# One-layer hybrid block with a top-4-of-32 expert FFN: the last two expert pairs written out of the loop

## The edit

The loop over bodies ends one body earlier on each engine, and pairs 14 and 15 are written out behind it. Pair 15 no longer chooses slots, gathers rows or adds biases for a following pair. Its chunks from 8 on come as single chunks, chunks 14 and 15 row by row, and chunks 22 and 23 first with their left columns and then the right ones row by row; the loop's odd pairs, which had their last four chunks in halves and rows, now have them in 2 MB units. In pair 15 x goes into the output's banks through matmuls with the identity, and the final norm reads those banks, one tile of 128 tokens after the other. The gain is spread during pair 15's gate product and copied to SBUF. The core of the diff:

```diff
+LAST = BODIES - 1
...
+        normfb = work[:, 3072:4096]
+        xn = (work[:, 4096:5120], work[:, 5120:6144])
+        final = ((6, 7), (2, 3))
...
-        def row_by_row(q):
-            return q >= 2 * CPP - 2
...
-                    if row_by_row(CPP * i + g + 2):
-                        for e in range(2):
-                            fill_half(p, i, g + e, src)
-                        fill_rows(p, i, g + 2, src)
-                        continue
...
+            def load_last():
+                p, i = PAIRS - 1, 1
+                def src(j, rows):
+                    return chunk(p, j, rows)
+                def piece(j, r, cols, name):
+                    sp.dma_start(ring[:, slot_of(i, j), r, cols],
+                                 src(j, ROWS)[:, r, cols]).then_inc(sem(name), 16)
+                def second(j):
+                    freed(p, j, False)
+                    sp.dma_start(ring[:, slot_of(i, j)].rearrange("p r n -> p (r n)"),
+                                 src(j, ROWS).rearrange("p r n -> p (r n)")).then_inc(sem(f"second_half{slot_of(i, j)}"), 16)
+                for g in (0, 4):
+                    for e in range(2):
+                        fill_unit(p, i, g + e, src)
+                for g in (8, 12, 16, 20):
+                    for e in range(2):
+                        fill_half(p, i, g + e, src)
+                    for e in range(2):
+                        if g in (8, 16):
+                            second(g + 2 + e)
+                    if g == 12:
+                        for r in range(ROWS):
+                            for e in range(2):
+                                if r == 0:
+                                    freed(p, 14 + e, False)
+                                piece(14 + e, r, slice(0, D), f"up_row{r}_{e}")
+                for e in range(2):
+                    freed(p, 22 + e, False)
+                    sp.dma_start(ring[:, slot_of(i, 22 + e), :, 0:HALF],
+                                 src(22 + e, ROWS)[:, :, 0:HALF]).then_inc(sem(f"down_left{e}"), 16)
+                for r in range(ROWS):
+                    for e in range(2):
+                        piece(22 + e, r, slice(HALF, D), f"down_right{r}_{e}")
+            with sp.Fori(1, LAST) as n:
                 for i in range(2):
                     load_pair(n, i, n * 2 + i)
+            load(PAIRS - 2, 0, lambda j, rows: chunk(PAIRS - 2, j, rows))
+            load_last()
...
-            for t in range(T):
-                for nh in range(NH):
-                    r = slice(nh * HALF, (nh + 1) * HALF)
-                    sp.wait_ge(sem("out_ready"), T * t + nh + 1)
-                    sp.dma_start(out_dram[:, t, r], x[:, t, r]).then_inc(sem("out_sent"), 16)
-            sp.wait_ge(sem("out_sent"), 16 * T * NH)
+            sp.wait_ge(sem("out_ready"), NH)
+            sp.dma_start(out_dram[:, 0, :], xn[0]).then_inc(sem("out_sent"), 16)
+            sp.wait_ge(sem("out_ready"), NH + 1)
+            sp.dma_start(out_dram[:, 1, 0:HALF], xn[1][:, 0:HALF]).then_inc(sem("out_sent"), 16)
+            sp.wait_ge(sem("out_sent"), 16 * 3)
...
+                if last:
+                    aside_used(act, 3)
+                    for nh in range(NH):
+                        act.wait_ge(sem("normf_wide"), nh + 1)
+                        act.copy(normfb[:, nh * HALF:(nh + 1) * HALF], bank[4 + nh][:]).then_inc(sem("normf_copied"), 1)
...
-            with act.Fori(0, BODIES) as n:
+            with act.Fori(0, LAST) as n:
+            pair_steps(LAST, 0, PAIRS - 2)
+            pair_steps(LAST, 1, PAIRS - 1, True)
+            act.wait_ge(ring_read, AHEAD + FRONT + PAIRS * CPP)
+            act.copy(yy[:, HALF:D], bank[5][:]).then_inc(sem("y1_ready"), 1)
+            aside_used(act, 4)
...
+            for t in range(T):
+                for nh in range(NH):
+                    act.wait_ge(sem("combined"), AHEAD + PAIRS * 4 - 2 * T + NH * t + nh + 1)
+                    act.activation((spare, sg)[t][:, nh * HALF:(nh + 1) * HALF], bank[final[nh][t]][:], ACT.Square,
+                                   accum_out=ssc[:, NH * t + nh:NH * t + nh + 1]).then_inc(sem("normf_sum"), 1)
+            act.wait_ge(sem("normf_rstd"), T)
+            act.wait_ge(sem("scaled"), 2 * T)
+            act.activation(xn[1][:, HALF:D], xn[1][:, HALF:D], ACT.Copy,
+                           scale=rstdc[:, 1:2]).then_inc(sem("right_ready"), 1)
+            act.wait_ge(sem("right_ready"), 1)
+            act.dma_start(out_dram[:, 1, HALF:D], xn[1][:, HALF:D]).then_inc(sem("out_sent"), 16)
...
+                    rowwise = last and j == 14
                     for e in range(2):
                         if rowwise:
-                            pe.wait_ge(sem(f"last_row0_{e}"), n * 16 + 16)
-                        else:
-                            pe.wait_ge(landed[slot_of(i, j + e) // 2], landed_at(n, i, j + e))
+                            pe.wait_ge(sem(f"up_row0_{e}"), 16)
+                            continue
...
+            def last_down(n, i):
+                p = PAIRS - 1
+                def operand(h):
+                    pe.wait_ge(sem("actT_ready"), p * 2 + h + 1)
+                def x_of(t):
+                    pe.wait_ge(sem("up_read"), p * 2 + 2)
+                    add_x(t, 1, True, False)
+                product(n, i, 2, 4, actT, operand, {1: lambda: x_of(0), 2: lambda: x_of(1)}, True, (0, 1, 2))
+                for e in range(2):
+                    pe.wait_ge(sem(f"down_left{e}"), 16)
+                for c in (6, 7):
+                    part(i, 2, 3, 4, actT, 0, c)
+                for c in (6, 7):
+                    for e in range(2):
+                        pe.wait_ge(sem(f"down_right{c % ROWS}_{e}"), 16)
+                    part(i, 2, 3, 4, actT, 1, c)
+                for t in range(T):
+                    for nh in range(NH):
+                        pe.wait_ge(sem(f"y{nh}_ready"), PAIRS)
+                        mm(bank[final[nh][t]][:], gtT[:, t * P:(t + 1) * P], yy[:, nh * HALF:(nh + 1) * HALF],
+                           False, True).then_inc(sem("combined"), 1)
+            def add_x(t, nh, first, last):
+                return mm(bank[final[nh][t]][:], ident, x[:, t, nh * HALF:(nh + 1) * HALF], first, last)
+            def spread_gain():
+                pe.wait_ge(sem("added"), ADDED + PAIRS * 4 - 4)
+                pe.wait_ge(sem("normf_in"), 32)
+                for nh in range(NH):
+                    mm(bank[4 + nh][:], ones[nh * E:nh * E + 1, :], bias[nh * E:nh * E + 1, HALF:D],
+                       True, True).then_inc(sem("normf_wide"), 1)
+            def left_x():
+                for t in range(T):
+                    add_x(t, 0, True, False)
+            def next_rows(p):
+                pe.wait_ge(sem("pick_ready"), p + 2)
+                pe.wait_ge(sem("added"), ADDED + p * 4)
+                gather()
...
+                product(n, i, 0, 0, xsT[i], lambda h: pe.wait_ge(sem("xs_ready"), p * 2 + h + 1),
+                        {2: spread_gain} if last else {})
...
-                product(n, i, 1, 2, xsT[i], lambda h: None, {2: gates_turned})
-                next_rows()
+                product(n, i, 1, 2, xsT[i], lambda h: None,
+                        {0: left_x, 2: gates_turned} if last else {2: gates_turned}, last)
+                if not last:
+                    next_rows(p)
+                if last:
+                    pe.wait_ge(sem("normf_copied"), NH)
+                    last_down(n, i)
+                    return
...
-                pe.wait_ge(sem("added"), ADDED + PASSES * PAIRS * 4 - T)
-            pe.wait_ge(sem("normf_in"), 32)
-            pe.wait_ge(sem("added"), ADDED + PAIRS * 4 - T)
-            for nh in range(NH):
-                mm(bank[6 + nh][:], ones[nh * E:nh * E + 1, :], bias[nh * E:nh * E + 1, HALF:D],
-                   True, True).then_inc(sem("normf_wide"), 1)
...
-                choose(p, i, pair)
+                if not last:
+                    choose(p, i, pair)
...
+                if last:
+                    return
...
+            def widened(t, nh):
+                r = slice(nh * HALF, (nh + 1) * HALF)
+                return dve.tensor_tensor(xn[t][:, r], bank[final[nh][t]][:], normfb[:, r], ALU.mult)
...
-            dve.wait_ge(sem("added"), ADDED + PAIRS * 4)
-            for t in range(T):
-                mean_of_halves(msc, ssc, t, "normf", T * (NH - 1) + t + 1)
-            for t in range(T):
+                dve.wait_ge(sem("resummed"), 2 * T)
+            for t in range(T):
+                dve.wait_ge(sem("normf_sum"), NH * t + 1)
+                widened(t, 0).then_inc(sem("scaled"), 1)
+                dve.wait_ge(sem("normf_sum"), NH * t + 2)
+                seq(dve.tensor_tensor(ssc[:, NH * t:NH * t + 1], ssc[:, NH * t:NH * t + 1],
+                                      ssc[:, NH * t + 1:NH * t + 2], ALU.add))
```

(123 more changed lines are left out.)

## The program it belongs to

```python
def moe(h, w_r, b_r, w_g, b_g, w_u, b_u, w_d, b_d):       # 256 tokens, 32 experts, top 4, D = D_FF = 1024, float32
    ...
    def expert_block(args):
        xb, e = args
        gt = jnp.minimum(xb @ w_g[e] + b_g[e], SWIGLU_LIMIT)
        up = jnp.clip(xb @ w_u[e] + b_u[e], -SWIGLU_LIMIT, SWIGLU_LIMIT)
        act = (up + 1.0) * (gt * jax.nn.sigmoid(SWIGLU_ALPHA * gt))
        return act @ w_d[e] + b_d[e]
    ...
def reference(...):
    ...                                                    # HGRN2 heads, pooling heads, projection, residual
    x = x + moe(h, w_router, b_router, w_gate, b_gate, w_up, b_up, w_down, b_down)
    return x * lax.rsqrt(jnp.mean(x * x, axis=-1, keepdims=True) + 1e-6) * norm_f_g
```

## The kernel as it stood

| | |
|---|---|
| median of 3 runs | 1061.63 us (1061.5 to 1061.93) |
| profiled execution | 1061.17 us, span 1059.3 us |
| TensorE (PE) busy | 975.7 us, 92% |
| TensorE weight loads (PEld) | 427.8 us, 40% |
| VectorE (DVE) busy | 258.1 us, 24% |
| ScalarE (ACT) busy | 104.0 us, 10% |
| GpSimd (POOL) busy | 16.5 us, 2% |
| DMA | 421.07 MB, mean 398 GB/s |
| chain that ended last | PE 61%, DMA 35% |

### One profiled run, no edit

How to read it: one execution, slowest core, us unless ns; L and a number is a source line. 1 busy time by engine, 2 the same in 40 slices (tenths; PEclk the granted TensorE clock), 3 DMA queues, 4 the chain that set the end, 5 groups by cost and what they waited for, 6 DMA issues and landing times.

```text
span 1059.3 us, 12363 instructions
## 1 busy us (share of the span) xinstructions
PE 975.7 (92%) x4992; PEld 427.8 (40%) x4992; DVE 258.1 (24%) x504; ACT 104.0 (10%) x160; POOL 16.5 (2%) x25
## 2 busy tenths in 40 slices
PE   8999999999999898998989898988989898988987
PEld 7675544343434342433324242424333242424332
DVE  2564332222122122212112112212121121222122
ACT  2432310001000000001000100001000100010001
POOL 1000000100000000000000000000000000000000
PEclk9999999999999999999999999999999999999999
DMA  9972789999999999999999999999999999999993
GB/s 317 405 302 97 282 300 421 415 419 428 428 429 421 430 428 428 425 427 430 428 428 424 428 429 429 424 428 428 429 425 428 428 428 428 424 428 429 429 423 123
DMA packets 47832, 421.07 MB, mean 398 GB/s; under 512 B 7490, under 2 KB 10434, under 8 KB 22084
## 3 DMA queue, kind: packets, MB, share of 16 engines
q1 hardware_dynamic: 41712, 414.20, 93.5%
q10 hardware_dynamic: 6100, 6.59, 2.0%
HBM read 419.73 MB, written 1.05 MB: 397 GB/s over the span
## 4 chain that ended last, share of the span: by engine, by line
PE 61%; DMA 35%; ACT 1%; issue 1%; DVE 1%; SPq 0%; DVEq 0%
PE bank L544 60%; DMA ring<-in_w_up 35%; ACT work L516 1%; PE bank L834 1%; DMA x<-in_x 0%; PE bank L553 0%; SPq L320 0%; PE bank L820 0%; DVE x L1204 0%; DVE work L897 0%; DVEq L79 0%; ACT work L410 0%; PE bank L683 0%; DVE work L1113 0%; DVE x L1183 0%
## 5 line engine op out<-in xcount | busy, mean ns | idle before, releaser
L544 PE MATMUL bank<-ring,work 128*64 128x512 f32 (+1 forms) x3200 | 745.5, 601 | 71.5 <-DMA ring<-in_w_up 49.5
L544 PEld LDWEIGHTS bank<-ring,work 128*64 128x64 f32 (+1 forms) x3200 | 256.7, 140 | 528.2 <-issue 528.0
L544 PE MATMUL bank<-work 128*32 128x32 f32 (+4 forms) x624 | 75.1, 299 | 2.7 <-POOL work L374 1.8
L1151 DVE TENSOR_SCALAR work<-bank 128x512 f32<-128x512 f32 x32 | 22.1, 692 | 212.1 <-PE bank L544 212.1
L1177 DVE COPY work<-bank 128x512 f32<-128x512 f32 x16 | 11.1, 691 | 253.1 <-PE bank L544 253.1
L544 PEld LDWEIGHTS bank<-work,hn 128*128 128x128 f32 x544 | 62.0, 192 | 13.7 <-issue 13.0
L544 PE MATMUL bank<-work,hn 128*128 128x128 f32 x544 | 65.2, 278 | 0.0
L544 PEld LDWEIGHTS bank<-work 128*32 128x32 f32 (+3 forms) x624 | 37.0, 138 | 43.4 <-issue 41.3
L1183 DVE TENSOR_TENSOR x<-bank,x 128x512 f32<-128x512 f32 x64 | 44.2, 691 | 11.8 <-PE bank L544 11.8
L1166 DVE TENSOR_SCALAR work<-bank 128x512 f32<-128x512 f32 x32 | 22.1, 691 | 86.4 <-PE bank L544 86.4
L544 PE MATMUL bank<-work,ring 128*128 128x256 f32 x192 | 42.1, 380 | 0.0
(11 more groups left out here) (133 smaller groups left out, 242.3 us busy)
## 6 DMA issues: line engine op xcount, KB each, us to landing
ring<-in_w_gate SPq DMA_DIRECT2D x60, 2048.0 KB, 27.2
ring<-in_w_up SPq DMA_DIRECT2D x60, 2048.0 KB, 26.4
ring<-in_w_down SPq DMA_DIRECT2D x42, 2048.0 KB, 26.9
ring<-in_w_down SPq DMA_DIRECT2D x24, 1024.0 KB, 25.6
ring<-in_w_down SPq DMA_DIRECT2D x32, 512.0 KB, 28.8
ring<-in_w_in SPq DMA_DIRECT2D x4, 2048.0 KB, 21.8
ring<-in_w_up SPq DMA_DIRECT2D x8, 1024.0 KB, 10.1
ring<-in_w_gate SPq DMA_DIRECT2D x7, 1024.0 KB, 11.0
```

The lines of the kernel that those rows point to most:

```text
L544: return pe.matmul(o, l, r, start=first, stop=last)
L1151: dve.tensor_scalar(by_row(gt, h), in_rows(bank[h][:]), LIMIT, None, ALU.min)\
```

## Measured

New time over old: 0.9932, so faster.

The changed kernel took 1054.75 us, median of 5 runs (1053.36 to 1056.82); the kernel before took 1061.51 us in the same comparison. The ratio is 0.9932, 95% interval 0.9921 to 0.9944: about 7 us faster. The forecast was 1053.7 us, 1051.0 to 1057.3 us. Among the runs of the kernel before that the experiments are compared with, one took 5733.6 us; it is in none of the ratios.

A forecast was written before the change was run, and what follows sets the result against it. The prediction had the weight stream bound the loop, and up's data landing, then TensorE and the norm, bound pair 15's end. Loop 1.5 + last product 4.4 + finish 2.5 = 8.4 us, less about 0.5, gave 1053.7 us (1051.0 to 1057.3).

The forecast's parts named there:

- the odd pairs' row transfers cost about 1.5 us in all: Loop: the weight stream dips about once per body; seven dips go, each 1% of a 26.5 us slice, worth about 1.5 us.
- up ends 3 us earlier: Pair 15: up's waits of 2.60 and 2.34 us close, two identity products (1.7 us) come in, 3 us earlier.
- of the gather's 3.84 us 2.1 us are gained: Pair 15, before down: the gather goes, but activations on VectorE take part of that time, so 2.1 us is left.
- the down product takes 0.7 us more: Pair 15's down product: it gives up its bias rows and gets two identity products, 0.7 us later.
- the weight stream stops setting the end: Pair 15: last bytes land near 1038, while TensorE works through down from 1032.11 to 1047.21 without waiting for data.
- the finish takes 9.6 us: After the last product: no additions, squares read banks, tile 0 scaled while tile 1 is squared; 12.1 to 9.6, 2.5 us saved.
- about 0.5 us lost to unrolled code and small transfers: Whole kernel: fetching unrolled code and small transfers takes back about 0.5 us of the 8.4 us sum.

The follow-up runs named there:

- the second trace: The changed kernel run once more with no edit: 1053.74 us, ratio 0.9919 to the kernel before.

## Review

### Why the kernel got faster, and where the prediction held

**The main cause** is pair 15, where no later pair can hide a delay. In the trace of the changed kernel TensorE goes from the second half of gate to the end of the down product in 42.6 us against 46.6 us before, and this is 4.0 of the 6.3 us between the two spans. Two things make it: the up product no longer waits 2.60 and 2.34 us for 2 MB transfers, and the gather (3.84 us) is gone. It works only because the down weights come in small pieces too. With up's chunks alone back in 2 MB transfers the kernel took 1057.6 us instead of 1053.74 on the same chip; with down's chunks alone in 2 MB transfers its ratio to the kernel before rose from 0.9919 to 0.9975, which takes back 5.9 of some 8.6 us. The parts do not add up: without the pieces in down, what up and the gather had gained ends in a wait of 3.84 us at down's first half, and the clock that fell in it costs 2.9 us more.

**Predicted: the odd pairs' row transfers cost about 1.5 us in all.** Right. With them alone taken out of the kernel before, it was 1.6 us faster (ratio 0.9985, interval 0.9976 to 0.9995), and a stretch that took 59.00 us took 58.72. In the first trace of the changed kernel none of it is seen at the start of pair 15's last stages (0.2 us), although the first of the 16 DMA engines finishes its part of a transfer 2.5 us earlier there (956.78 against 959.28 us): the last engine ran 2.4 us further behind the first than in the trace before, and TensorE waits for the last. The Trainium skill, in "DMA: Bandwidth & Descriptors", section "Why a DMA increments its semaphore by 16 and not by 1", says that up to 16 engines finish a transfer independently and only the full count means that all has landed; the landings here agree, with parts of that transfer 1.9 to 4.3 us apart.

**Predicted: up ends 3 us earlier, since its waits of 2.60 and 2.34 us close and two identity products of 1.7 us come in.** Right: the 26.5 us from gate's second half to the end of up became 23.4. The two products took 1.98 us. This is the largest single term.

**Predicted: of the gather's 3.84 us 2.1 us are gained, as VectorE's work takes part of that time.** Right in the schedule (5.0 to 2.9 us; with the gather put back 2.06 us more). In time it is not shown: with the gather put back the median rose by 0.8 us, and four runs of each kernel do not tell this from 2.1. A fall of the clock can take part of the gain back: in one trace of the changed kernel the granted clock fell to 1.2 GHz for 3.4 us behind the idle time that the gather had filled, which cost 1.7 us. In three other traces with the same idle time of 1.5 us (the changed kernel's first, and those with up's transfers or the norm as before) it stayed at 2.4 GHz, and with the gather in place too. So the fall is seen once in four, and that it explains the difference is not shown.

**Predicted: the down product takes 0.7 us more, two identity products in place of the bias rows.** It was 1.2 us (15.1 to 16.3): the two products take 1.13 us each, where the prediction had taken about 0.9, a quarter of the 3.70 us for four combinations.

**Predicted: the weight stream stops setting the end, as its last bytes land near 1038 us while TensorE works through down.** TensorE does go through down without a wait for data in the changed kernel, but not with the margin of the kernel before. There the last piece landed complete at 1040.02 us, 7 us ahead of the product's end at 1047.21. The change moved TensorE forward and the stream hardly: in the first trace of the changed kernel the chunks for the second half of down landed at 1035.37 us and were used from 1035.94. The prediction gave the small pieces of down no part in this, and that was its missing step: without them the kernel gives back 5.9 us.

**Predicted: the finish takes 9.6 us, because the additions are gone and the norm goes tile by tile.** It took 10.0 us (10.4 in the second trace), down from 12.1. That the size was nearly right is luck, since the reason was mostly another. With additions and norm done the old way, but the norm's gain spread and copied earlier, the finish still took only 10.75 us. The squares end as late as before there (5.19 us after the first combination), but VectorE no longer waits 1.24 us for the gain. So about 1.3 us come from the gain being ready, and only 0.3 to 0.7 us from tile by tile. That small part is paid for with 4.2 us of identity products on TensorE, which in the trace without them is in large part time in which it waits for weights: the whole kernel took 1054.07 us without them and 1053.74 with them, no difference that these runs can tell.

**Predicted: about 0.5 us lost to unrolled code and small transfers.** No run measures this term alone. The code transfers of 16 KB went from 14 to 17. The Trainium skill, in "Runtime: NRT & Kernel Launch", section "Instruction fetch mechanics", calls the cost of crossing such a block mostly hidden. Here most of them moved little or nothing, but one engine dropped 1.7 us further behind at one near 235 us in a trace of the changed kernel, and 1.5 us at one near 985 us with the norm as before, and neither lag was made up in the saturated stream. The transfer near 235 us is not due to the unrolled code: it is there too (234.68 us) when only the loop's transfers are changed in the kernel before.

In all, the forecast added up to 7.9 us and the medians moved by 6.8 us. The loop and up terms held, down and the finish each came out about half a microsecond worse than forecast, and the gather's worth in time is open.

### What to carry to other kernels

The last iteration of a streamed loop deserves its own code. Work for a successor that does not exist, and transfers larger than what the compute engine eats at once, can hide inside the loop behind the weight stream, but at the end they lie on the path (3.9 us for up's large transfers here, 2.1 us of schedule for a gather of 3.84). Cut the pieces smaller only there, since in the loop they cost bandwidth (0.3 us of 59 here), and cut them for every product that follows, or the gain turns into a wait one stage later. Before moving work to another engine to shorten the last microseconds, check what really holds them: here an operand prepared too late cost more than the order of the norm.

### What the runs showed of the hardware that was not expected

- The slowest of 16 engines sets when a transfer has landed. In one trace its lag was picked up early (1.7 us right behind a 16 KB code transfer near 235 us) and carried almost unchanged over 760 us of saturated stream (4.5 us apart at 237, 4.3 at 1000). Of seven traces with a code transfer near 235 us, four show a step of 0.5 to 1.7 us within 10 us of it and three one of 0.2 us or less. The lag differs from one execution to the next, and so do the times (1052.1 to 1056.8 us for the changed kernel); that the one makes the other is not shown, as the two traces lie only 0.8 us apart.
- Granted clock on the last pair: behind half a stretch of idle time (1.49 us busy of 3) it was at 2.4 GHz throughout in one trace and at 1.2 GHz for 3.4 us in another of the same kernel. Around a wait of 3.84 us it was at 1.2 GHz for 6.8 us. Taking work off TensorE can thus give part of the time back, as it did in that one trace.
- Where weights set the pace, a fall of the clock costs nothing. In the kernel before with its odd pairs in units, 32 matmuls of up in pair 15 took 8.69 instead of 7.09 us behind a wait of 2.61 us, and the next wait for weights was 0.74 us where it had been 2.34.
- Small pieces lower the stream's rate a little at the end: the last weights landed 40.1 and 40.8 us after the start of gate's second half in the two traces of the changed kernel, 39.7 us with pieces in down alone, and 39.4 us with pieces in up alone.
